# Values of two pairs of key blocks in one run, in the Exp pass of stick-breaking attention

### Which function is being tuned?

```python
for blk in range(L // SB_BLOCK):            # 128 queries
    q0 = blk * SB_BLOCK
    kend = q0 + SB_BLOCK
    logits = jnp.einsum('bqhd,bkhd->bhqk', q[:, q0:kend], k[:, :kend]).astype(jnp.float32) * scale
    mask = ki < qi
    log_fail = jnp.where(mask, jax.nn.log_sigmoid(-logits), 0.0)
    between = lax.cumsum(log_fail, axis=3, reverse=True) - log_fail
    w = jnp.where(mask, jnp.exp(jax.nn.log_sigmoid(logits) + between), 0.0)
    outs.append(jnp.einsum('bhqk,bkhd->bqhd', w.astype(v.dtype), v[:, :kend]))
```

### What does the change do?

Values are issued only in every second step: those of the tasks of three and two steps before, four tasks in one run. The weights get a ring of eight buffers instead of six. The background budget of a Softplus step counts such a run. Folds are taken strictly in the order of their tasks, and a diagonal block is ready for folding five tasks later instead of three.

```diff
-NWT = 6
+NWT = 8
...
     def folds(seq, n, atleast):
 
-        ready = [T for T in unfolded if T["n"] <= n - (3 if T["i"] >= 0 else 2)]
+        ready = list(itertools.takewhile(lambda T: T["n"] <= n - (5 if T["i"] >= 0 else 2), unfolded))
         if len(ready) < atleast and not any(T["closes"] for T in ready):
             return
...
-    def room(T, folding, m):
+    def room(T, folding, posts, m):
 
         w = 512 - T["q0"]
         cols = 3 * w - 60
+        if posts:
+            cols -= 240 + sum(532 - X["q0"] for X in posts)
         if folding:
             cols -= 240 + sum(min(280, 532 - X["q0"]) for X in folding)
...
+    exps = [k for k, g in enumerate(groups) if g[0]["ph"] == 1]
+    post_at = {k + 3 for k in exps[0::2]}
+
     P.steps = []
     ex = []
-    for gi in range(len(groups) + 2):
+    for gi in range(len(groups) + 3):
...
-        for T in (groups[gi - 2] if gi >= 2 else []):
-            if T["ph"] == 1:
-                S.posts.append(T)
-                S.need_post[T["n"]] = []
-                need(S.need_post[T["n"]], ("v", T["hp"] // 2, T["c"] - T["c"] % 2, 0))
+        for T in (groups[gi - 3] + groups[gi - 2] if gi in post_at else []):
+            S.posts.append(T)
+            S.need_post[T["n"]] = []
+            need(S.need_post[T["n"]], ("v", T["hp"] // 2, T["c"] - T["c"] % 2, 0))
...
-            bg_step(S.bg_f, grp[0]["hp"], room(grp[0], S.folds, m) + (512 if first else 0))
+            bg_step(S.bg_f, grp[0]["hp"], room(grp[0], S.folds, S.posts, m) + (512 if first else 0))
```

More of the change, by code:

```diff
@@ L1 @@
+import itertools
 import numpy as np
```

### What does the profiler show before the change?

One profiled execution on the slowest core, in us unless ns is written; L12 is line 12 of the kernel. 1 busy time (PEld: TensorE's weight loads), 2 busy tenths in 40 slices (PEclk: granted clock), 3 DMA queues, 4 the chain that ended last, 5 costly groups with the idle time before them and its releaser, 6 DMA issues.

```text
span 1292.5 us, 23760 instructions; the slowest of 8 cores (1287.0 to 1292.5 us)
## 1 busy us (share of the span) xinstructions
PE 1196.9 (93%) x7812; PEld 498.5 (39%) x7812; DVE 724.7 (56%) x1195; ACT 825.0 (64%) x984; POOL 121.8 (9%) x201
## 2 busy tenths in 40 slices
PE   2899999999999999999999999899899799999997
PEld 1444446332334333334333344333234244444443
DVE  2449875664766676566567657656621332232266
ACT  3627772888988888888889888888854022122132
POOL 2300010010000101000000000000012011100022
PEclk9999999998999999999999999999899899999999
DMA  9756659413221423131322042114039435461634
GB/s 230 159 89 102 98 96 192 74 31 76 57 57 50 77 70 56 51 75 41 66 69 62 22 101 57 41 50 93 15 104 243 45 34 58 38 84 17 221 140 162
DMA packets 134822, 110.05 MB, mean 85 GB/s; under 512 B 85936, under 2 KB 115248, under 8 KB 134704
## 3 DMA queue, kind: packets, MB, share of 16 engines
q1 hardware_dynamic: 69920, 84.04, 22.1%
q0 software_dynamic: 64784, 24.48, 18.5%
HBM read 103.94 MB, written 28.44 MB: 102 GB/s over the span
## 4 chain that ended last, share of the span: by engine, by line
PE 71%; ACT 13%; issue 8%; DVE 4%; DMA 3%; POOL 1%; ACTq 0%; DVEq 0%; SPq 0%; POOLq 0%
PE ps L839 10%; PE ps L975 9%; PE ps L858 9%; PE ps L657 6%; PE ps L707 6%; PE ps L967 4%; PE ps L990 4%; PE ps L909 4%; ACT spt L1129 4%; ACT wtb L1129 4%; PE ps L960 4%; PE ps L703 3%; PE ps L940 3%; PE ps L671 3%; PE ps L880 2%
## 5 line engine op out<-in xcount | busy, mean ns | idle before, releaser
L1129 ACT ACTIVATE wtb<-ps 128x1024 bf16<-128x1024 f32 (+2 forms) x320 | 273.3, 894 | 69.5 <-PE ps L839 58.5
L1129 ACT ACTIVATE spt<-ps 128x1024 bf16<-128x1024 f32 (+2 forms) x320 | 278.3, 895 | 36.3 <-PE ps L839 27.0
L839 PE MATMUL ps<-qT,kT 64*128 64x512 bf16 (+3 forms) x1280 | 215.0, 354 | 20.8 <-ACT spt L1129 10.8
L858 PE MATMUL ps<-spt,cb 128*128 128x512 bf16 (+3 forms) x640 | 175.7, 357 | 5.0 <-ACT wtb L1129 4.4
L1156 ACT ACTIVATE gs<-ps,bgate 128x512 f32<-128x512 f32 x64 | 43.9, 687 | 185.1 <-PE ps L975 185.1
L707 PE MATMUL ps<-hT,wst 128*128 128x512 bf16 x512 | 149.0, 383 | 0.0
L1496 DVE TENSOR_TENSOR tt<-ps,gs 128x512 f32<-128x512 f32 x64 | 44.2, 692 | 176.8 <-ACT gs L1156 176.8
L839 PEld LDWEIGHTS ps<-qT,kT 64*128 64x128 bf16 x1280 | 62.2, 93 | 193.9 <-issue 185.6
L975 PE MATMUL ps<-hT,wst 128*128 128x512 bf16 x512 | 117.9, 384 | 0.0
L909 PE MATMUL ps<-wtb,vtok 128*64 128x512 bf16 (+3 forms) x640 | 90.3, 360 | 1.5 <-DVE vtok L1213 0.9
L1254 DVE SCALAR_TENSOR_TENSOR acc<-xraw,convw,acc 128x2048 f32<-128x2048 f32 x36 | 84.6, 2349 | 5.0 <-ACT acc L1032 2.5
(11 more groups left out here) (146 smaller groups left out, 1454.7 us busy)
## 6 DMA issues: line engine op xcount, KB each, us to landing
seg<-cs_rows SPq DMA_DIRECT2D x32, 512.0 KB, 4.6
wst<-w_in POOLq DMA_DIRECT2D x32, 256.0 KB, 6.4
wst<-w_in POOLq DMA_DIRECT2D x5, 1024.0 KB, 14.7
region<-x SPq DMA_DIRECT2D x8, 512.0 KB, 13.8
xmore<-x SPq DMA_DIRECT2D x8, 512.0 KB, 14.7
sz_rows<-zst SPq DMA_DIRECT2D x32, 128.0 KB, 4.9
xs_rows<-xst SPq DMA_DIRECT2D x16, 256.0 KB, 3.2
xsc<-xs_rows SPq DMA_DIRECT2D x16, 256.0 KB, 2.9
```

What stands on the lines that cost most here:

```text
L839: ins = e.matmul(ps[b0 + a_][:, q0:512], lhsT=kT[par][pr, c * 128:(c + 1) * 128], rhs=qT[par][pr, Q * 512 + q0:(Q + 1) * 512], start=opens ...
L858: ins = e.matmul(ps[b0 + a_][:, q0:512], lhsT=CB(CI_NEGGE), rhs=sap[:, a_, :], start=opens, stop=not opens, skip_group_check=True)
L1129: e.activation(out=dst, in_=psall[:, b0:b0 + 2, q0:512], func=fn).then_inc(*weighed.up(n))
```

### How fast was the old version?

| | |
|---|---|
| time, median of 3 runs (range) | 1290.52 us (1289.75 to 1292.28) |
| the profiled execution's time | 1294.02 us |
| its span, slowest core (all cores) | 1292.5 us (1287.0 to 1292.5) |
| TensorE matmul busy | 1196.9 us, 93% |
| ScalarE busy | 825.0 us, 64% |
| VectorE busy | 724.7 us, 56% |
| granted TensorE clock, by core | 0.990 to 0.996 of full |
| TensorE in the chain that ended last | 71% |

### Faster or slower?

The edit cost 1.4% of the run time.

The changed kernel takes 1310.16 us (median of 5 runs, 1309.12 to 1338.04) against 1291.31 us beside it (median of 5 runs, 1289.75 to 1294.30): 18.9 us more by the medians; the ratio of the undisturbed runs is 1.0138 with a 95% interval of 1.0124 to 1.0151. In one run of the five (1338.04) the cores of one die had a lower granted clock (0.962 to 0.984), and it is left out of the ratio.

The account below looks back on a forecast made before the run. The prediction took TensorE as the bound around the change. It summed 1290.5 us, plus 16 for Exp passes, minus 8 for later folds, to 1298 us, range 1280 to 1310.

Parts of the forecast that it names:

- the uneven steps: Exp passes: a short and a long step together take 5.1 us instead of 4.76, 16 us more in 16 passes.
- that sum: Exp passes, TensorE and ScalarE: added waits against saved TensorE work, about 1 us more a pass, 16 us in 16.
- the saved changes of shape: TensorE in Exp passes: a step without values saves two tile-shape changes, 0.22 us for two steps, 18 us in all.
- waits in a short step: Exp passes: TensorE, with only 0.22 us of background, waits about 0.23 us for the first logits slot, 0.35 for the second.
- The budget for background only moves it: Softplus steps: counting values against the background budget only moves background work; no time was put on it in the forecast.
- The folds: Later folds should lose most of the 8.7 us of waits for VectorE's masks, entered as 8 us less.
- The way to a faster kernel that was named: Unseen slack hides uneven steps, saved shape changes and fold waits count largely: about 1275 us; chance of over 0.2% faster 0.28.

### Why the prediction had the direction right and the time 12 us too low

The prediction said 1298 us, range 1280 to 1310, slower as the likeliest; measured were 1310.16 us.

**The main cause was foreseen.** Most of the loss comes from the uneven steps: values of four tasks in every second step of an Exp pass. With that alone, on the kernel before, the time was 1308.80 instead of 1291.64 us, 17.2 us more where the whole change costs 18.9, and all of it in the Exp passes (386.2 to 403.5 us, summed on one core). The prediction followed two steps, came to 5.1 us where it had 4.76 before, and put 16 us on the whole kernel; the trace has 5.14 us, and 4.8 before. The mechanism is the one named: only two slots for logits, so in a short step TensorE stands still until an Exp is done, and in a long one ScalarE waits 1.04 us behind 0.98 us of values. Moving background of 0.22 us from a long step into a short one, twice a pass, shortened a pass by 0.42 us, and a kernel with the runs of four from 1306.47 to 1297.23 us: time in a short step is free.

**Both sides of that sum were too large, and that they met at 16 us is in part luck.** The prediction priced the saved changes of shape at 18 us (0.22 for two steps), so that waits of some 34 us stand behind its 16. Measured, an Exp pass keeps TensorE busy 0.28 to 0.34 us less, 5 us in 16 passes, and idle 1.1 to 1.4 us more, some 20 us. The prediction's waits in a short step were 0.23 us for the first slot and 0.35 for the second; the chain after has 0.21 us, and scores of 0.62 instead of 0.57 us. The saving was half imagined: the run of four tasks does take 0.98 us instead of 2 x 0.55, but the first sums of a short step, which should have fallen from 0.54 to 0.43 us, take 0.59 us, because they now start after a wait. The Trainium skill says that a change of tiling mode drains TensorE (TensorEngine Tiling (Array Packing), Key Properties). The trace agrees for the values, which take 0.12 us less with one change than with two. The Trainium skill also says that a single isolated matmul can't hide its drain, while in a stream each costs about as many cycles as it has columns (TensorE: Matmul & The Clock Gate, Step-by-step: what each phase is for). That fits the 0.59 us after a wait.

**"The budget for background only moves it" is the step that failed.** The change also counts a run of values against the background that a Softplus step may hold, and the prediction put the price of this deduction at nothing. With the deduction taken out of the change the kernel took 1306.47 us, 3.7 us less, and its passes 733.0 instead of 740.5 us, 7.5 less; the part outside the passes was longer in that run, so the price lies between the two. The passes show why it has one. With the deduction TensorE has 8.2 us less work in Softplus passes, but they are only 3.5 us shorter: more than half of the work had been filling waits. The Exp passes have 5.0 us more work and are 11.0 us longer. What was put off came due ahead of the values that need it, in two Exp passes of 31 to 32 us instead of 24.5 to 25.5, where TensorE waits 0.94 us for a copy and ScalarE has no logits. Put on the kernel before alone, a deduction of this kind cost 21.9 us (1313.84 against 1291.93): work on TensorE in the passes stayed the same to 1.0 us, and 17.7 us of waits were added. The prediction read the deduction as a sum over the kernel and didn't ask when the postponed projections are needed.

**The folds were right in kind.** 8.7 us of waits for masks fell to 0.7. With the later folds alone the Softplus passes gave 7.8 us; the time gave 4.8 us and not 8, since Exp passes took 2.1 us back, which no run explains.

On one core the passes add up by single steps: 722.7 before, -5.7 with the folds, +16.0 with the runs of four, +7.5 with the deduction, 740.5 after. The times of the same kernels give -4.8, +19.7 and +3.7 us. So of the 12 us by which 1298 was too low, 4 to 7.5 are the deduction's, 2 to 3 the folds', and up to 4 the runs'. Taken alone, on the kernel before, the three changes give -4.8, +17.2 and +21.9 us, 34 us together, and the whole change costs 18.9: they don't simply add, and why the deduction costs so much less inside the change no run shows.

**The way to a faster kernel that was named** (slack that hides the uneven steps) exists only as far as somebody fills it: with two matmuls moved into the short steps, the later folds and no deduction the kernel was still at 1297.23 us, slower than before. What is open: values three steps after their Exp, but two tasks in every step, brought the Exp passes back to 387.0 us, and yet that kernel cost 10.5 us in the passes against the folds alone, by sending more values into Softplus passes; the runs of four have this lag for half of their tasks, but as many values in each pass as before, and their Softplus passes show no such cost. A run with only the lag and no work moved was not made.

### What carries over to other kernels?

Where two engines hand work to and fro through two buffers, count each step and not the sum: work bunched into every second step is paid for when the step is longer than the other engine's share, and the time left in the short one is lost unless something else is put into it. A saving by fewer changes of shape shows only where the engine doesn't wait next, so see what stands ahead of the cheaper instruction. And when a budget shrinks, ask where the postponed work is needed next: filler taken from a place where the engine waited anyway saves little there, and costs in full where it comes due.

### What did the runs show that I had not expected?

Two sum matmuls of 512 columns took 0.54 us after a change of shape and 0.59 us after a wait, so waiting cost them at least as much as the change that was saved. Sixteen projection matmuls done just before the values that need them cost 1.76 us, and then 0.70 us of copy and 0.14 us back to TensorE on top: the wait for fresh values is nearly half as long as the work. And with the deduction alone, taking background out of Softplus passes, in which TensorE was busy 88 to 98% of the time, made one shorter by 0.3 us (for 0.89 us of work) and another by nothing (for 0.32 us).
